# Chunk loop of a gated linear attention: keys and queries in two planes by position parity, one score product per head over 64 partitions

## The edit

Forward and backward are merged. Keys are one tile with two planes, and so are queries. At each level plane 0 holds, for every position, the copy that this level's products use, and plane 1 the copy of the other direction; which direction sits in which plane changes with the position's block. One product per head over its own 64 partitions then gives the scores of both directions, 128 columns wide, and the two heads of a tile write to different banks. The zeroed copies of the queries go. VectorE and GpSimd multiply plane 0 of the level below, ScalarE copies plane 1, each in two instructions of 256 elements per partition (one of 512 at the last level), and write into the planes in which the next level wants them. The gates of both directions lie in one tile, and their products for the next level are formed in one instruction.

```diff
-        first = [sb(f"{n}_first", BY_HEAD if n[0] == "q" else W) for n in ("qf", "kf", "qb", "kb")]
-        mid = [[sb(f"{n}_mid{i}", BY_HEAD if n[0] == "q" else W) for i in range(2)] for n in ("qf", "kf", "qb", "kb")]
+        TWO, PLANE = [P, 2, CT, P], CT * P
+        keys_at = [sb(f"keys{i}", TWO) for i in ("_first", 0, 1, "_end")]
+        queries_at = [sb(f"queries{i}", TWO) for i in ("_first", 0, 1, "_end")]
+        gates_in = [sb(f"b_gates{i}", TWO) for i in range(2)]
...
-        PF, PB = ([sb(f"{n}{l}", [P, CT, P >> l]) for l in range(1, LEVELS + 1)] for n in ("pf", "pb"))
+        blocks = [sb(f"blocks{l}", [P, 2, CT, P >> l]) for l in range(1, LEVELS + 1)]
...
+        def at_level(tiles, l):
+            return tiles[0] if l == 0 else tiles[3] if l == LEVELS else tiles[1 + l % 2]
+        def walk(tile, start, *dims):
+            whole = tile[:]
+            return bass.AP(tensor=whole.tensor, offset=whole.offset + start, ap=[list(whole.ap[0]), *[list(d) for d in dims]])
+        def splits(l):
+            return (0, 1) if l < LEVELS - 1 else (None,)
+        def source(tile, l, bit, kept):
+            if bit is None:
+                return walk(tile, kept * PLANE, (P, CT), (1 << l, 2), (1, 1 << l))
+            return walk(tile, kept * PLANE + (bit << (l + 1)), (4 << l, PLANE >> (l + 2)), (1 << l, 2), (1, 1 << l))
+        def target(tile, l, bit, kept):
+            flip = kept if bit is None else kept ^ bit
+            step = (1 << l) + (-PLANE if flip else PLANE)
+            if bit is None:
+                return walk(tile, flip * PLANE, (P, CT), (step, 2), (1, 1 << l))
+            return walk(tile, flip * PLANE + (bit << (l + 1)), (4 << l, PLANE >> (l + 2)), (step, 2), (1, 1 << l))
+        def factors(r, l, bit, queries):
+            size = PLANE >> l
+            start, step = (size + 1, -size - 1) if queries else (1, size - 1)
+            tile = gates_in[r] if l == 0 else blocks[l - 1]
+            if bit is None:
+                return walk(tile, start, (2, CT), (step, 2), (0, 1 << l))
+            return walk(tile, start + 2 * bit, (4, PLANE >> (l + 2)), (step, 2), (0, 1 << l))
...
+        def raise_used(eng, tiles, r, l, queries):
+            for bit in splits(l):
+                last = eng.tensor_tensor(target(at_level(tiles, l + 1), l, bit, 0), source(at_level(tiles, l), l, bit, 0),
+                                         factors(r, l, bit, queries), ALU.mult)
             return last
-        def both_heads(x, l, a):
-            return arr(x, l)[:].rearrange("p h j (n two a) -> p h (j n) two a", two=2, a=a)
-        def twice(p, a):
-            return bcast_inner(p, a).unsqueeze(1).to_broadcast([P, 2, p.shape[1], a])
+        def pairs_of(r, l):
+            return (gates_in[r] if l == 0 else blocks[l - 1])[:].rearrange("p d j (n two) -> p (d j n) two", two=2)
...
-                    pool.tensor_scalar(first[KF][:], f[:], -1.0, 1.0, ALU.mult, ALU.add)
-                    pool.tensor_scalar(first[KB][:], b[:], -1.0, 1.0, ALU.mult, ALU.add).then_inc(init_p, 1)
+                    for d in range(2):
+                        last = pool.tensor_scalar(walk(keys_at[0], d * PLANE, (2, PLANE // 2), (1 - PLANE if d else 1 + PLANE, 2)),
+                                                  walk(gates_in[r], d * PLANE, (2, PLANE // 2), (1, 2)), -1.0, 1.0, ALU.mult, ALU.add)
+                    last.then_inc(init_p, 1)
                     pool.wait_ge(init_p, n * 3 + 1)
-                    pool.tensor_tensor(kd[:], first[KF][:], first[KB][:], ALU.add).then_inc(init_p, 1)
+                    pool.tensor_tensor(kd[:], keys_at[0][:, 0, :, :], keys_at[0][:, 1, :, :], ALU.add).then_inc(init_p, 1)
...
-                        pool.tensor_tensor(halves(arr(KF, l + 1)[:], l)[:, :, 0, :], halves(arr(KF, l)[:], l)[:, :, 0, :],
-                                           bcast_inner(pf[:, :, 1], 1 << l), ALU.mult)
-                        if l < LEVELS - 1:
-                            pool.tensor_tensor(halves(arr(KB, l + 1)[:], l)[:, :, 1, :], halves(arr(KB, l)[:], l)[:, :, 1, :],
-                                               bcast_inner(pb[:, :, 0], 1 << l), ALU.mult)
-                            pool.tensor_tensor(PB[l][:].rearrange("p j n -> p (j n)"), pb[:, :, 0], pb[:, :, 1], ALU.mult)
-                        elif not is_first(n):
+                        raise_used(pool, keys_at, r, l, False)
+                        if l == LEVELS - 1 and not is_first(n):
                             pool.wait_ge(st, n * 2)
-                        ins = pool.tensor_tensor(PF[l][:].rearrange("p j n -> p (j n)"), pf[:, :, 0], pf[:, :, 1], ALU.mult)
+                        pb = pairs_of(r, l)
+                        ins = pool.tensor_tensor(blocks[l][:].rearrange("p d j n -> p (d j n)"), pb[:, :, 0], pb[:, :, 1], ALU.mult)
                         ins.then_inc(up_p, 1)
...
-                        for x, h in ((QF, 0), (KF, 1), (QB, 1), (KB, 0)):
-                            if x == KB and l == LEVELS - 1:
-                                continue
-                            if x in (QF, QB) and l < LEVELS - 1:
-                                nc.scalar.activation(both_heads(x, l + 1, 1 << l)[:, :, :, h, :],
-                                                     both_heads(x, l, 1 << l)[:, :, :, h, :], ACT.Copy)
-                                continue
-                            last = raise_level(lambda dst, src, at: nc.scalar.activation(dst, src, ACT.Copy), x, l, h)
+                        for tiles in (queries_at, keys_at):
+                            for bit in splits(l):
+                                last = nc.scalar.activation(target(at_level(tiles, l + 1), l, bit, 1),
+                                                            source(at_level(tiles, l), l, bit, 1), ACT.Copy)
                         last.then_inc(up_a, 1)
...
-                    for x, gate in ((QF, "ff"), (QB, "fb")):
-                        for half, at in enumerate(HALVES):
-                            last = dve.tensor_tensor(first[x][at, half, :, :], inp["q"][r][at, :, :], inp[gate][r][at, :, :],
-                                                     ALU.mult)
+                    for d in range(2):
+                        last = dve.tensor_tensor(walk(queries_at[0], PLANE - d * PLANE, (2, PLANE // 2), (1 + PLANE if d else 1 - PLANE, 2)),
+                                                 walk(inp["q"][r], 0, (2, PLANE // 2), (1, 2)),
+                                                 walk(gates_in[r], d * PLANE, (2, PLANE // 2), (1, 2)), ALU.mult)
                     last.then_inc(init_v, 1)
...
-                        if l < LEVELS - 1:
-                            dve.tensor_tensor(both_heads(QF, l + 1, 1 << l)[:, :, :, 1, :], both_heads(QF, l, 1 << l)[:, :, :, 1, :],
-                                              twice(pf[:, :, 0], 1 << l), ALU.mult)
-                            dve.tensor_tensor(both_heads(QB, l + 1, 1 << l)[:, :, :, 0, :], both_heads(QB, l, 1 << l)[:, :, :, 0, :],
-                                              twice(pb[:, :, 1], 1 << l), ALU.mult).then_inc(up_v, 1)
-                        else:
-                            raise_level(lambda dst, src, at: dve.tensor_tensor(
-                                dst, src, bcast_inner(pf[at, :, 0], 1 << l), ALU.mult), QF, l, 1)
-                            raise_level(lambda dst, src, at: dve.tensor_tensor(
-                                dst, src, bcast_inner(pb[at, :, 1], 1 << l), ALU.mult), QB, l, 0).then_inc(up_v, 1)
+                        raise_used(dve, queries_at, r, l, True).then_inc(up_v, 1)
...
-                        out = bank[2 * ((l + 1) % 2) + j // 2][:, (j % 2) * 2 * P:(j % 2 + 1) * 2 * P]
-                        for keys, queries, w in ((KF, QF, 1), (KB, QB, 0)):
-                            mm = pe.matmul(out.rearrange("p (h n two a) -> p h n two a", h=2, two=2, a=1 << l)[:, :, :, w, :],
-                                           arr(keys, l)[:, j, :],
-                                           arr(queries, l)[:, :, j, :].rearrange("p h (n two a) -> p h n two a", two=2,
-                                                                                 a=1 << l)[:, :, :, w, :],
-                                           start=True, stop=True)
+                        for half, at in enumerate(HALVES):
+                            mm = pe.matmul(bank[2 * ((l + 1) % 2) + half][:, j * P:(j + 1) * P],
+                                           at_level(keys_at, l)[at, 0, j, :], at_level(queries_at, l)[at, 0, j, :], start=True, stop=True)
                     mm.then_inc(lvl, 1)
...
-                        pe.matmul(bank[4][:, at], end[QF][:, j, :], s_fwd[r][:, j, :], start=(j == 0), stop=False,
+                        pe.matmul(bank[4][:, at], queries_at[3][:, 1, j, :], s_fwd[r][:, j, :], start=(j == 0), stop=False,
                                   skip_group_check=True)
...
```

(70 more changed lines are left out.)

## The program it belongs to

```python
def hgrn2_chunkwise(q, k, v, log_f):
    ...
    def step(state, chunk):
        qc, kc, vc, lf = chunk
        b = jnp.cumsum(lf, axis=2)
        inter = jnp.einsum('bhtd,bhde->bhte', qc * jnp.exp(b), state)
        diff = b[:, :, :, None, :] - b[:, :, None, :, :]
        decay = jnp.exp(jnp.where(incl, diff, -jnp.inf))
        scores = jnp.einsum('bhtd,bhsd,bhtsd->bhts', qc, kc, decay)
        intra = jnp.einsum('bhts,bhse->bhte', scores, vc)
        b_last = b[:, :, -1:, :]
        new_state = (jnp.exp(b_last[:, :, 0, :])[..., None] * state
                     + jnp.einsum('bhsd,bhse->bhde', kc * jnp.exp(b_last - b), vc))
        return new_state, inter + intra
...
    hg = hgrn2_direction(qh, vh, heads(f_fwd), lbh, False) + hgrn2_direction(qh, vh, heads(f_bwd), lbh, True)
```

## Baseline

| | |
|---|---|
| time, median of 3 runs | 2839.56 us (2836.2 to 2841.27) |
| the profiled execution's own time | 2837.49 us |
| its span | 2835.9 us |
| PE busy | 2344.2 us (83%) |
| PEld (weight load) busy | 1891.9 us (67%) |
| DVE busy | 1582.7 us (56%) |
| ACT busy | 1204.2 us (42%) |
| POOL busy | 1165.1 us (41%) |
| first and last score product (L1521) start | 770.1 and 1364.1 us |

### Its profile

The page is one execution under the profiler, slowest core; times in us unless marked ns, Lnnn a source line. Parts: engine busy times, 40 slices in busy tenths (PEclk is TensorE's granted clock), DMA queues, the critical chain, the costliest instruction groups (busy, mean ns, idle before and its releaser), DMA issues. The chain is left out here.

```text
span 2835.9 us, 38892 instructions
## 1 busy us (share of the span) xinstructions
PE 2344.2 (83%) x11447; PEld 1891.9 (67%) x11448; DVE 1582.7 (56%) x1911; ACT 1204.2 (42%) x1650; POOL 1165.1 (41%) x1104
## 2 busy tenths in 40 slices
PE   6789949989699999987399960999999999999930
PEld 2358836667588888876388850777878777777720
DVE  1221136665287787888622233575565577676739
ACT  1422236654144444444211111555555556465624
POOL 1533321111165555566322215345343546345535
PEclk9889979999899999988699975999999999999965
DMA  8959933345744546521333315576585777877738
GB/s 300 353 213 347 365 145 137 140 149 205 245 149 151 185 143 214 164 64 45 99 119 134 132 60 156 181 271 255 211 291 220 274 274 282 305 267 257 294 142 354
DMA packets 313981, 587.95 MB, mean 207 GB/s; under 512 B 21632, under 2 KB 144632, under 8 KB 310411
## 3 DMA queue, kind: packets, MB, share of 16 engines
q1 hardware_dynamic: 267354, 415.51, 42.6%
q0 software_dynamic: 37296, 137.46, 12.9%
q10 hardware_dynamic: 9216, 33.56, 2.9%
HBM read 447.99 MB, written 138.46 MB: 207 GB/s over the span
## 5 line engine op out<-in xcount | busy, mean ns | idle before, releaser
L2186 DVE TENSOR_TENSOR e_w_lo<-e_raw,e_w_hi 128x2048 fp32r<-128x2048 f32 x128 | 375.8, 2973 | 117.3 <-ACT e_w_hi L2125 108.7
L2125 ACT ACTIVATE e_w_hi<-e_raw 128x2048 fp32r<-128x2048 f32 x192 | 357.2, 1908 | 150.1 <-issue 86.6
L2093 POOL TENSOR_TENSOR e_w_lo<-e_raw,e_w_hi 128x2048 fp32r<-128x2048 f32 x64 | 329.5, 5169 | 141.8 <-ACT e_w_hi L2125 134.4
L1587 PE MATMUL fill_ps<-h_slice,fill_w 128*128 128x512 f32 x864 | 224.9, 408 | 0.0
L2271 PE MATMUL e_gate_ps<-e_w_hi,e_x_hi 128*128 128x512 f32 x384 | 160.9, 419 | 40.8 <-DVE e_x_lo L2203 39.6
L1587 PEld LDWEIGHTS fill_ps<-h_slice,fill_w 128*128 128x128 f32 x864 | 160.7, 194 | 30.4
L1521 PE MATMUL h_bank<-qf_mid,kf_mid 128*128 128x128 f32 x768 | 153.5, 282 | 22.8 <-DVE score L1410 19.3
L1311 POOL TENSOR_TENSOR kf_mid<-kf_mid,pf 128x256 f32<-128x256 f32 x80 | 84.3, 1053 | 196.4 <-PE h_bank L1521 167.5
L2271 PE MATMUL e_up_ps<-e_w_hi,e_x_hi 128*128 128x512 f32 x384 | 157.5, 410 | 0.0
L2271 PE MATMUL e_up_ps<-e_w_lo,e_x_hi 128*128 128x512 f32 x384 | 156.0, 406 | 0.0
L2271 PE MATMUL e_up_ps<-e_w_hi,e_x_lo 128*128 128x512 f32 x384 | 155.7, 406 | 0.0
(11 more groups left out here) (375 smaller groups left out, 5541.7 us busy)
## 6 DMA issues: line engine op xcount, KB each, us to landing
e_raw<-in_expert_w_gate SPq DMA_DIRECT2D x128, 512.0 KB, 6.6
e_raw<-in_expert_w_up SPq DMA_DIRECT2D x128, 512.0 KB, 8.0
e_raw<-in_expert_w_down SPq DMA_DIRECT2D x64, 1024.0 KB, 6.5
h_slice<-hh SPq DMA_DIRECT2D x80, 512.0 KB, 6.1
fill_w<-w SPq DMA_DIRECT2D x36, 1024.0 KB, 5.8
ada<-in_ada_w SPq DMA_DIRECT2D x12, 2048.0 KB, 13.7
ybuf<-e_y ACTq DMA_DIRECT2D x48, 512.0 KB, 6.7
hh<-h_st POOLq DMA_DIRECT2D x32, 512.0 KB, 6.6
```

Of the source, the lines that this page charges most:

```text
L1587: mm = pe.matmul(fill_ps[u % 2][:], f_w[u % 3][:, k, a, :], hs[:, k, b, :], start=(k == 0 and term == 0), stop=(k == KD - 1 and term == 2))
L2093: pool.tensor_tensor(w_lo[p][:], raw[p][:], w_hi[p][:].bitcast(F32), ALU.subtract).then_inc(lo_done[p], 1)
L2125: nc.scalar.activation(w_hi[p][:], raw[p][:], ACT.Copy).then_inc(hi_done[p], 1)
L2186: dve.tensor_tensor(w_lo[p][:], raw[p][:], w_hi[p][:].bitcast(F32), ALU.subtract).then_inc(lo_done[p], 1)
```

## Forecast, written ahead of the run

TensorE was taken to bound the chunks with fill, VectorE and then GpSimd those without. Twelve chunks with fill saving about 74 us and four without saving 30 sum to 104 us: 2736 us, between 2700 and 2787.

## Timing with the edit

Faster: a run takes 2.7% less time than it did.

The kernel after takes 2761.97 us (median; 2758.57 to 2766.39, 3 runs) against 2839.56 us before: ratio 0.973, 95% interval 0.9704 to 0.9756, 77.6 us less.

The account below looks back on a forecast made before the run.

Parts of the forecast that it names:

- Overlap, 0.6 us off each level: Chunks with fill: two heads' products run side by side, up to 0.9 us off a level, 0.6 taken, 4.2 us a chunk.
- the changes between 64 and 128 partitions: Around the fill matmuls: switching partition counts costs TensorE time, allowed for in taking 0.6 of 0.9 us a level.
- Level 0: First level, chunks with fill: contiguous operands, together with fewer waits for VectorE, give another 2 us a chunk.
- TensorE's waits for VectorE's copies: Chunks with fill: fewer waits for VectorE, together with contiguous operands at level 0, give another 2 us.
- The case without overlap: Chunks with fill: if product pairs do not overlap, twelve save 25 us, time about 2785 us; chance 0.3.
- VectorE's relief: Query multiplications: two of 256 elements a level at 0.45 to 0.55 us each, 7 us less a chunk.
- the first queries: VectorE's work at the start of a chunk: about 1 us less, on top of 7 us from the levels.
- with fill only TensorE counts: Twelve chunks with fill: TensorE alone sets their length, busy 36.8 of 40 us before the change.
- Chunks without fill: Last four chunks: from about 32.5 us each to 25 us, four save 30 us.
- GpSimd did not become the limit: Chunks without fill: GpSimd keeps two multiplications of about 1.05 us and was to become the next limit.
- The rival that did not come: GpSimd's multiplications: scattered writes double their time, 14 us more a chunk, 2885 us; little weight, slower 0.04.

## Looking back

### Why the prediction was right, and where its steps missed

The forecast was 2736 us, between 2700 and 2787, faster with a chance of 0.94. 2762 us lies inside. The gain was 77.6 us where the sum had 104; the direction and the overlap were right, several terms were not.

**Main cause of the outcome.** Products over disjoint halves of TensorE's array ran side by side. With the order of the products alone changed, so that all of one head came ahead of all of the other, eight products took 1.64 us in place of 1.10 (1.70 in the kernel before), the chunk loop grew by 62.0 of the 84.3 us that it had lost, and the kernel took 2836.55 us, 0.34% under the kernel before. The kernel before with its products in another order, so that each writes to the other bank than the one ahead, gained nothing (2840.17 beside 2839.3 us; eight products in 1.74 us). Whether the overlap also needs the different banks was not tried.

**Overlap, 0.6 us off each level: nearly right, the changes between 64 and 128 partitions were mis-sized.** The products gave 1.70 - 1.10 = 0.60 us a level. But the fill matmuls between them grew from 2.82 to 2.94 us for twelve, with the change between 64 and 128 partitions on both sides, so a level gained 0.51 us (4.55 to 4.04). The 0.6 was meant to be net of that: 0.9 for the overlap less 0.3 for the changes. Pairs of instructions 112 ns apart make 0.90 us for the eight products, an estimate from the trace; the other 0.2 of the 1.10 us are the first and the last gap, 0.21 us each, and the fill has 0.1 more. The Trainium skill, "TensorEngine Tiling (Array Packing)", section "Key Properties", says that tiles run weight loads and matmuls in parallel and that a change of mode drains the engine. The trace agrees with the first by the pair of orders (1.10 and 1.64 us for the same products); the 0.1 us in the fill and the two longer gaps go with the second, but no run took the changes away alone.

**Level 0: a wrong reason.** The prediction held that the products of level 0 were slow because their operands were not contiguous. What sets most of it is the clock. With the old operands the eight products took 1.82 to 1.84 us in the four chunks with fill in which the granted clock was at its full level (1.70 at other levels), and 3.44 us where it was at the lower one, 0.50, with products 0.43 us apart and not 0.22. So the operands can be worth 0.14 us there at most. TensorE waits 0.7 us for VectorE just ahead of level 0 in chunks of both kinds, so that wait alone does not tell in which of them the clock is low; this stays open. Kernel before, at the full clock:

```profile
1004.83 0.50 PE L1521 MATMUL h_bank<-qf_first,kf_first 128*128 128x128 f32 x2 [0.70 <-DVE score L1410]
...
1006.67 0.72 PE L1587 MATMUL fill_ps<-h_slice,fill_w 128*128 128x512 f32 x2
```

Kernel before, at the low clock:

```profile
925.49 0.80 PE L1521 MATMUL h_bank<-qf_first,kf_first 128*128 128x128 f32 x2 [0.70 <-DVE score L1410]
...
928.65 0.63 PE L1521 MATMUL h_bank<-qb_first,kb_first 128*128 128x128 f32 x2
928.93 2.05 PE L1587 MATMUL fill_ps<-h_slice,fill_w 128*128 128x512 f32 x4
```

Kernel after:

```profile
876.20 1.73 PE L1511 MATMUL h_bank<-queries_first,keys_first 64*128 64x128 f32 x16 [1.23 <-DVE score L1415]
877.85 3.58 PE L1574 MATMUL fill_ps<-h_slice,fill_w 128*128 128x512 f32 x10
```

3.44 us became 1.65, partly because the clock came back sooner: the granted clock is 0.50 in the first stretch and 0.63 in the second (columns: start:end, length, busy us of PE, PEld, DVE, ACT and POOL, PEclk, DMA share, GB/s):

```profile
925.50:928.90 3.40, 3.40 (x16) 3.40 (x17) 3.40 (x5) 1.57 (x4) 2.28 (x3) 0.50 1.02 399
```

```profile
876.20:877.80 1.60, 1.60 (x16) 1.43 (x16) 1.60 (x3) 1.60 (x4) 0.00 (x0) 0.63 1.14 343
```

Over the eleven chunks with fill behind the first, the products of level 0 took 27.8 us before and 15.6 us after, 1.1 us a chunk. In the last three chunks, with the clock low throughout, eight products of level 0 take 3.58 us before, 3.02 us with the heads' products apart and 2.01 us after (from 1264.57 to 1266.58 us in its trace): the overlap holds at the lower level too, and is worth 1.0 us there. TensorE's waits for VectorE's copies, which the prediction also wanted shorter, shrank by 0.5 us a chunk: over the twelve chunks they sum to 23.3 us before and 17.7 us after. All terms together, a chunk with fill gained 4.7 us where 6.2 was forecast, 56 us in place of 74. Those 18 us are most of what the gain fell short; 2 us more are in the chunks without fill, and 9 us lie outside the loop, where nothing was changed (a start 5.4 us later, 3.4 us more behind it). (The two traces differ by 75.5 us, the medians by 77.6, so these parts add up to between 2 and 3 us more than the medians fell short.)

**The case without overlap: 2785 us forecast, 2836.55 measured.** Here the terms come apart. In the twelve chunks the overlap itself was to be worth 49 us, and with the products of the heads apart they took 49.8 us longer. The rest, level 0 and the waits, was to save 25 us there even without overlap, and saved 6.5, with the changes between 64 and 128 partitions still in place: this is the term that was mis-sized. The four chunks without fill were to save 30 us in either case, and saved 15.8 without the overlap.

**VectorE's relief: too large per operation.** Halving the elements of the multiplications was to save 8 us a chunk; busy time fell by 5.3. They were to take 0.45 to 0.55 us each and take 735 ns on average. The five of 160 that met no instruction of GpSimd took 0.41 us; the 154 that shared at least half of their time with one took 0.75 us. The two whole-array multiplications at the first queries, 1395 ns each, 2.8 us a chunk, cost as much as the four on 64 partitions that they replaced, at 686 to 784 ns each; 1 us had been credited. Relief alone, tried in the kernel before by multiplying one head's queries only, shortened the loop by 1.3 us a chunk with fill and by 4.2 us without, 32.3 us in all. It is a second cause, not the main one. It also shows that the prediction's "with fill only TensorE counts" was too strict, as did 0.9 us of multiplications put back on VectorE at each level of the kernel after: 1.8 us a chunk with fill came back, of 6.4 us added.

**Chunks without fill: the right size from a wrong picture, so by luck.** 25 us a chunk was forecast and 26.8 came; before it was 33.8, where the prediction read 32.5. 28 us were saved where the prediction had 30, and put all 30 down to VectorE's relief. But GpSimd did not become the limit: it is busy 75 of 108 us and VectorE 99. Nor is VectorE all of it. With the products of the heads apart these four chunks took 12.2 us longer while VectorE was busy only 94.6 of 119 us, so the products' own time lies in their chain; with the multiplications put back on VectorE they took 14.5 us longer, 3.6 a chunk, where 5.7 a chunk were added. So the work of both engines shows in the length of these chunks, which fits a chain that passes through both.

**Sum of parts.** With the products of the heads apart the change still shortened the loop by 22.3 us (6.5 with fill, 15.8 without); VectorE's relief in the old layout gave 32.3. The gap of 10 us is mostly with fill, 15.6 against 6.5, about what 0.1 us for seven levels of twelve chunks (8.4 us, an estimate) would take away. That match is an argument, not a test.

**The rival that did not come.** Scattered writes into two planes were to double GpSimd's multiplications and give 2885 us. They take 898 ns, where they took 1053 and 1008 ns.

**Open.** TensorE's granted clock in the chunks without fill fell from 0.82 to 0.73, and the sixteen matmul instructions of a level's eight products take 2.08 us there where the clock is low, 1.16 us where it is high. What that costs was not settled: holding the clock at 0.89 with extra matmuls made the four chunks 7.4 us longer, with those matmuls standing between the products.

### What to carry to other kernels

If matmuls contract over 64 partitions, put the two of a pair on partitions 0 to 63 and 64 to 127 and issue them in turn: here the order alone was worth 67 us of 2840. They wrote to different banks here, and one bank for both was not tried. Padding the other half with zeros costs TensorE the same columns and whoever makes the padded copies twice the elements: 512 in place of 256 for VectorE's and ScalarE's work on the queries. When a part is left out to weigh its cost, compare the stretch and not the whole time if anything later depends on data: a run here gained 15.6 us from fewer expert blocks.

### What the runs showed of the hardware

Two float32 products that contract over 64 partitions each, on different halves, start 0.14 us apart, on average over eight issued in turn (1.10 us); with four on one half ahead of four on the other, 0.20 to 0.21 (1.64 us); over 128 partitions, 0.21 to 0.22 (1.70 us). So 64 partitions by themselves save next to nothing.

VectorE's multiplications with two SBUF operands can double in time beside GpSimd. Kernel after, at the end of the loop:

```profile
1281.80 0.74 DVE L1181 TENSOR_TENSOR queries<-queries,blocks 128x256 f32<-128x256 f32 x2
...
1284.50 1.31 DVE L1181 TENSOR_TENSOR queries_end<-queries,blocks 128x512 f32<-128x512 f32 x1
```

```profile
1284.20 1.06 POOL L1181 TENSOR_TENSOR keys_end<-keys,blocks 128x512 f32<-128x512 f32 x1 [3.60 <-PE h_bank L1511]
```

At 1281.80 us GpSimd idles, and two multiplications of 256 elements take 0.74 us together. At 1284.50 it is at work, and one of 512 takes 1.31 us; the shortest of that form is 667 ns. The Trainium skill, "SBUF — State Buffer", section "Who interferes with whom", says that a VectorE instruction with two SBUF inputs contends with a GpSimd instruction that reads SBUF; the traces agree, by 0.67 against 1.31 us here. Over the loop, VectorE's multiplications of 256 elements after the change took 0.41 us where they met no instruction of GpSimd and 0.75 us where they shared at least half of their time with one; those of 512 elements before it took 0.68 and 1.07 us. Not every one beside GpSimd is slow: all sixteen of the form with 512 elements shown above ran beside it, and their median is 692 ns. A half of the elements took 0.6 of the time even alone (0.41 of 0.68 us), and after the change 154 of 160 ran beside GpSimd, where before it 134 of 160 did. No run took GpSimd's work away alone.
